# Down-projection weights of 32 experts asked for by ScalarE on its own hardware DMA queue, instead of by SyncE

## What was changed

The body of SyncE keeps only the two gate/up halves of the next expert. ScalarE gets a function that waits for the same two semaphores (down matmuls of the slot's previous expert, and of its extra tiles) and asks for the down weights on its own hardware queue. It calls it once ahead of the loop, for expert 3, behind all its work for the experts 0 to 2, and then at the end of the body of each expert e, for expert e+1, behind the gate exponentials of e. The special order for e = 4, 5 and 30 is gone.

```diff
@@ sp_experts
             def body(it, u, e):
 
-                def next_down():
-                    p, n = slot_before(e)
-                    eng.wait_ge(first.down, p + 2)
-                    stand_alone(eng)
-                    eng.wait_ge(more_.down, n + 1)
-                    stand_alone(eng)
-                    load_down(u, e)
-                down_first = isinstance(e, int) and (e == NE - 2 or e in (U + 1, U + 2))
-                if down_first:
-                    next_down()
                 if not (isinstance(e, int) and e == NE - 1):
                     next_gate_up(after(it, u)[1], e + 1)
-                if not down_first:
-                    next_down()
@@ act_experts
+            def next_down(u, e):
+
+                p = e - U
+                at = KEPT_AT + (FIRST[p] if isinstance(e, int) and e < 2 * U else p)
+                src = ov_first[0:1, at:at + 1] if isinstance(e, int) else ov_first[0:1, bass.ds(at, 1)]
+                n = eng.value_load(src, min_val=0, max_val=NOV)
+                eng.wait_ge(first.down, p + 2)
+                stand_alone(eng)
+                eng.wait_ge(more_.down, n + 1)
+                stand_alone(eng)
+                eng.dma_start(wdn[u], A["w_down"][bass.ds(e, 1)].rearrange("o p a n -> (o p) a n")).then_inc(w_dn[u], 16)
+
             def body(it, u, e):
...
                 gate_exp(tiles[u], first, u, e)
                 more_rows((u + 1) % U, e)
+                if not (isinstance(e, int) and e == NE - 1):
+                    next_down(after(it, u)[1], e + 1)
...
             hidden_out(tiles[2], first, 2)
             for e in range(1, U):
                 more_rows(e - 1, e)
+            next_down(0, U)
             experts(eng, body)
             hidden_out(tiles[LAST[1]], first, NE - 1)
```

## The program it belongs to

```python
def expert_block(args):
    xb, e = args                       # rows of the tokens of expert e, 1024 wide
    hid = jax.nn.silu(xb @ w_gate[e]) * (xb @ w_up[e])     # 1024 -> 512
    return hid @ w_down[e]                                  # 512 -> 1024
...
contrib = (ys[dest] * sw[:, None]).astype(h.dtype)
out = jnp.zeros((m, d), h.dtype).at[stok].add(contrib)
```

## Baseline

| what | value |
|---|---|
| time before, median of 3 runs | 1387.43 us (1385.04 to 1387.83) |
| the profiled execution: its time, its span | 1388.69 us, 1387.0 us |
| mean granted TensorE clock | 0.973 |
| TensorE matmul busy / ScalarE busy, share of the span | 92% / 25% |
| hardware queue q1 (all of SyncE's transfers) | 285.12 MB, 52.4% of 16 engines' span |
| gate/up requests: count, size, issue to landing | 62, 2048 KB, 27.0 us |
| down requests: count, size, issue to landing | 32, 2048 KB, 30.3 us |
| chain that ended last | PE 67%, DMA 16% (13% waits for w_down), DVE 9% |
| gate/up matmuls of one expert, down matmuls of one expert (chain) | 7.02 us, 3.58 us |
| from the end of a tile's gate/up matmuls to its turned hidden activations in SBUF (chain, 996.64 to 1001.08) | 4.4 us |
| gather of token rows with the DMA engines partly free (chain, at 869.41) | 3.04 us |

### One profiled run, no edit

The page is one execution under the profiler, slowest core; times in us unless marked ns, Lnnn a source line. Parts: engine busy times, 40 slices in busy tenths (PEclk is TensorE's granted clock), DMA queues, the critical chain, the costliest instruction groups (busy, mean ns, idle before and its releaser), DMA issues.

```text
span 1387.0 us, 20749 instructions
## 1 busy us (share of the span) xinstructions
PE 1280.7 (92%) x7392; PEld 638.6 (46%) x7393; DVE 612.6 (44%) x1058; ACT 351.2 (25%) x759; POOL 160.1 (12%) x278
## 2 busy tenths in 40 slices
PE   4989999998999999999999999999999987898886
PEld 1446666566854444554445555433333322333222
DVE  1477787874213343349686625312222212122115
ACT  1322332421135442221467510101111101111012
POOL 4011111102020000000000001411122211121110
PEclk9999999999999999999999999999999999899999
DMA  9172534330173110014212384789999999999995
GB/s 372 63 259 72 185 121 168 138 108 17 48 234 102 46 46 0 0 66 152 61 53 115 138 341 191 270 340 400 396 374 418 401 406 422 408 405 408 413 397 215
DMA packets 40570, 304.00 MB, mean 219 GB/s; under 512 B 7980, under 2 KB 8132, under 8 KB 22944
## 3 DMA queue, kind: packets, MB, share of 16 engines
q1 hardware_dynamic: 31952, 285.12, 52.4%
q0 software_dynamic: 8528, 17.67, 4.0%
HBM read 299.49 MB, written 13.75 MB: 226 GB/s over the span
## 4 chain that ended last, share of the span: by engine, by line
PE 67%; DMA 16%; DVE 9%; ACT 3%; issue 3%; POOL 2%; DVEq 0%; SPq 0%; ACTq 0%; POOLq 0%
PE bank L885 19%; DMA arena<-in_w_down 13%; PE bank L2986 10%; PE bank L816 8%; PE bank L3004 7%; PE bank L931 3%; PE bank L993 2%; PE bank L2971 1%; PE bank L1007 1%; DMA arena<-in_ada_w 1%; PE bank L1232 1%; PE bank L1176 1%; DVE side L1518 1%; PE bank L1153 1%; PE bank L920 1%
## 5 line engine op out<-in xcount | busy, mean ns | idle before, releaser
L885 PE MATMUL bank<-hT,arena 128*128 128x512 f32 x656 | 290.8, 598 | 0.0
L2986 PE MATMUL bank<-arena,hT 128*64 128x512 f32 x1012 | 230.8, 606 | 16.9 <-DMA arena<-in_w_gu 16.9
L885 PEld LDWEIGHTS bank<-hT,arena 128*128 128x128 f32 x656 | 123.3, 191 | 147.4 <-issue 144.1
L2986 PEld LDWEIGHTS bank<-arena,hT 128*64 128x64 f32 x1012 | 72.0, 139 | 155.6 <-issue 134.1
L3004 PE MATMUL bank<-arena,yT 128*64 128x512 f32 x512 | 124.3, 630 | 14.0 <-DMA arena<-in_w_down 12.2
L3174 DVE TENSOR_SCALAR hT<-hT 128x256 f32<-128x256 f32 x32 | 9.4, 295 | 249.0 <-ACT hT L3112 249.0
L816 PE MATMUL bank<-arena,yT 128*128 128x512 f32 x256 | 116.1, 608 | 2.4 <-DVE yT L1778 2.3
L3112 ACT ACTIVATE hT<-bank 128x256 f32<-128x256 f32 x32 | 12.3, 384 | 264.8 <-PE bank L2986 264.8
L816 PEld LDWEIGHTS bank<-arena,yT 128*128 128x128 f32 x256 | 48.6, 194 | 61.1 <-issue 57.3
L931 PEld LDWEIGHTS bank<-arena 64*64 64x64 f32 x1856 | 60.1, 136 | 26.1 <-issue 12.2
L3004 PEld LDWEIGHTS bank<-arena,yT 128*64 128x64 f32 x512 | 36.2, 143 | 77.3 <-issue 61.4
(11 more groups left out here) (498 smaller groups left out, 1672.1 us busy)
## 6 DMA issues: line engine op xcount, KB each, us to landing
arena<-in_w_gu SPq DMA_DIRECT2D x62, 2048.0 KB, 27.0
arena<-in_w_down SPq DMA_DIRECT2D x32, 2048.0 KB, 30.3
arena<-in_w_in SPq DMA_DIRECT2D x53, 512.0 KB, 3.6
arena<-in_ada_w SPq DMA_DIRECT2D x24, 1024.0 KB, 5.4
arena<-in_w_ada SPq DMA_DIRECT2D x8, 1024.0 KB, 9.5
arena<-in_w_out SPq DMA_DIRECT2D x8, 1024.0 KB, 9.0
arena<-in_w_ada SPq DMA_DIRECT2D x8, 512.0 KB, 7.2
arena<-expert_rows SPq DMA_DIRECT2D x4, 1024.0 KB, 8.8
```

The lines of the kernel that those rows point to most:

```text
L885: last = T.matmul(bank[0:rows, :], w[:, k, 0:rows], hT[:, k, :], start=k == 0, stop=k == KD - 1)
L2986: last = T.matmul(banks[1 + ub][MT * h:MT * h + MT, :], tile.xT[:, k, :], weights[:, :, 256 * h:256 * h + 256], start=k == 0, stop=k == KD ...
```

## On the chip

Change in run time: +0.89%.

The changed kernel took 1396.49 us (median of 7 runs, 1394.52 to 1404.76) against 1386.64 us before (median of 7, 1384.26 to 1387.83). The ratio is 1.0089, with a 95% interval of 1.0065 to 1.0113: slower, by about 10 us. The profiled execution took 1396.18 us, with a span of 1394.5 us.

The account below looks back on a forecast made before the run. The prediction took the weight stream on the DMA engines as the bound (0.99 busy at 400 GB/s) and summed 1387 + 6 (start) + 5 (end) to about 1398 us, range 1387 to 1407 us.

Parts of the forecast that it names:

- The weight stream is the bound; count idle DMA time and what follows the last bytes.: Weight stream, 900 to 1346 us: DMA engines 0.99 busy, so idle time and work following the last bytes decide.
- The first down requests come about 28 us later and leave a gap: +6 us.: Start: nothing asked for from 900 to 912 us; 4 MiB move 10 us later, existing gaps return 4 us: +6 us.
- At the end gate/up of expert 30 becomes the last thing waited for: 8 us later against the stream, 3 us given back.: End: the scatter waits behind gate/up of expert 30, 8 us later; a faster scatter may return 3 us: +5 us.
- The steady state is the same 6 MiB per expert: nothing.: Steady state: each expert still moves the same 6 MiB, so no cost.
- The request costs ScalarE nothing.: ScalarE: a request takes well under 1 us in a 12 us period, and ScalarE is 25% busy: no cost.
- The other side: two queues feed the engines better.: Rival: 412 GB/s instead of 400 over 446 us gives back 13 us, ending at 1385 or 1382 us; faster 0.12.

## Looking back

### Why the prediction was right, and which of its steps were not

The time came out as forecast: about 10 us slower (1396.49 against 1386.64 us, ratio 1.0089), where 1398 us was predicted. That the total agrees so closely is in part luck, as the points below show.

The main cause is the queue of its own, through the order of the weight stream near its end: there the down weights pass gate/up weights that were asked for before them, so that gate/up of the last experts lands later, with half of its matmuls (3.65 us), the gate chain (4.4 us) and the down matmuls (3.65 us) still to come. The numbers that show it: with the down weights on the second queue but asked for about as early as before, the kernel was still slower by 0.96% (0.74 to 1.18); with nothing but those of the last four experts moved there, it was slower by 0.96% (0.77 to 1.15), as much as the whole change; and with all from expert 3 on moved and asked for in time, taking those four off the second queue again brought the cost down to 0.35% (0.22 to 0.48).

In the changed kernel itself a second cause stands beside it, the late requests. Of the 11.7 us by which the down matmuls of expert 30 came later there, 7.6 us are additional idle time of the DMA engines (4.7 us of it net from the late start, 2.9 us from later on) and only 4.1 us are the order. No run took the order alone out of the changed kernel with its requests left late, so how much each is worth there is read from this split and not shown by a run.

Point by point:

- **"The weight stream is the bound; count idle DMA time and what follows the last bytes."** This held, up to TensorE's clock, which a wait of some 4 us brought down for the next 16 matmuls (1.7 us on the path in the run with only the last four on the second queue). The DMA engines were 0.99 busy before.
- **"The first down requests come about 28 us later and leave a gap: +6 us."** Right in its sign and nearly in its size. The request moved from 897 to 925.5 us, the engines' share from 900 to 912 us fell from 1.02 to 0.33, 8.1 us were lost up to 85 us behind the first expert and 3.4 us came back: +4.7 us. Those 3.4 us did not come back where the prediction had them, from 910 to 930 us (0.74 busy before, 0.69 after), but in a gap from 1000 to 1020 us (0.88 before, 1.00 after). On one queue, with only the requests for experts 3 to 5 made late, the kernel was 6.4 us slower (0.45%, 0.30 to 0.61).
- **"At the end gate/up of expert 30 becomes the last thing waited for: 8 us later against the stream, 3 us given back."** The mechanism is right, and the runs that moved only the last four experts' requests show it; the sizes were off. The prediction took all of expert 31's 6 MiB, 15 us, to follow the down weights of 30 in the kernel before. In the trace the DMA engines already fell from 0.86 busy (1344 to 1350 us) to 0.42 (1350 to 1360 us), so only about 8 us of work were left behind the landing at 1345.8 us (0.86 of 4.2 us and 0.42 of 10 us), and the loss against the stream was 4.1 us. From the start of those down matmuls to the first addition it was 18.3 us before and 17.0 us after: 1.3 us given back, not 3. The scatter did get faster (it landed after 5.8 us instead of 7.8), but the chain of the changed kernel no longer goes through it: the last part of gate/up of expert 31 landed at 1366.62 us, and VectorE, which takes the gate of 31 ahead of the additions, was through with it only at 1371.2 us and began the additions at 1372.54 us.
- **"The steady state is the same 6 MiB per expert: nothing."** This step failed. With the second hardware queue in use the gathers of token rows on GpSimd's queue slowed from 9.4 to 13.3 us, TensorE stood 10.22 and 8.97 us for two of them where it had stood 4.15 us once, and 2.9 us of idle DMA time appeared past 165 us behind the first expert. With the down weights of experts 3 to 27 on the second queue, asked for in time, and those of the last four off it, 0.35% (0.22 to 0.48) was left; TensorE stood 9.80 and 10.49 us for gathers there, and idle DMA time was 4.0 us above that of before. That the gathers are all of the 0.35% is not shown. The term put at nothing (2.9 us) and the end put too high (5 us, against 4.1 - 1.3 = 2.8 us) nearly cancelled, which is luck.
- **"The request costs ScalarE nothing."** Right: 0.35 us each, and ScalarE is 25% busy before and after.
- **"The other side: two queues feed the engines better."** Not seen. The changed kernel moved 391 GB/s from 900 to 1346 us against 400, and in stretches where the engines were full the figures are the same (408 against 404 GB/s from 1070 to 1120 us, 410 against 414 from 1120 to 1170 us). The Trainium skill, DMA: Bandwidth & Descriptors, section "Issuing engines are not separate DMA queues", says that requests from different engines end on the same 16 DMA engines and interleave, and that a second issuer saves issue time only. The trace agrees: the same rate in full stretches.

That the down weights pass the others is seen in their landing: 15.3 us, while a gate/up half takes 24.4 us from its request. The Trainium skill, DMA: Bandwidth & Descriptors, section "Queues, rings and completion order", has each DMA engine take turns between the queues with work for it, packet by packet. That fits: 2 MiB on the one queue against several halves of 2 MiB waiting on the other get a share well above their part of the bytes.

What does not add up, and stays open: a late start alone costs 0.45%, the end on the second queue alone 0.96%, the rest of the second queue 0.35%, and all together only 0.89%. Part of that is visible. Where the requests are late, the early gap leaves more work in the queue, so that the gap near 1000 us of before (0.88 busy) is filled; with the start put back on SyncE and the rest left late, only 0.27% came back, because 6.8 us of idle time opened up there. How the late requests soften the order at the end was not taken apart by a run. The traces suggest one way: in the changed kernel the down weights of experts 30 and 31 were asked for only at 1341.12 and 1353.23 us, when gate/up of 30 had all but landed (1346.3 us) or had landed, so they hardly passed it; with only the last four on the second queue they were asked for at 1325.02 and 1338.35 us, and gate/up of 30 landed at 1350.2 us. The end also can't be cured by its last two requests: with those of experts 30 and 31 back on SyncE the kernel still took 1398.13 us, since gate/up of 29 and 30 had fallen back by then.

### What to carry to other kernels

When loads for one consumer are split over two queues, ask not for the rate but for the order: the small stream overtakes the large one, and at the end of a bandwidth-bound stretch the last bytes to land should be those with the least work behind them (down weights with 3.7 us of matmuls, not gate/up weights with 12 us of chain). Read it in the waits: when idle time moves from one weight tensor to another and the GB/s stay the same, the order has changed (400 GB/s both times with only the last four moved, and 12.3 us slower). And a request moved to another engine's program comes when that engine gets to it; look at the first few, where the queue is still short and each late one leaves the DMA engines idle.

### What the runs showed of the hardware that was not expected

- A second busy hardware queue slowed the small indirect gathers on the software queue: 9.4 us to 13.3 us from issue to landing (12.4 to 13.8 us in every run with the second queue in use throughout, 9.4 to 9.7 us in those with one queue or with only four requests on the second), and the scatters from 8.2 to 11.0 us.
- The 16 DMA engines do not run dry together: at the end of the stream of the kernel before their mean share fell over some 14 us, 0.86 from 1344 to 1350 us and 0.42 from 1350 to 1360 us, though no further weights were asked for after 1329.6 us.
- Late requests on the one queue cost at least as much (1402.37 us, 1.0102 to 1.0145) as late requests on the second (1396.49 us, 1.0065 to 1.0113). TensorE's waits for down weights were 43.7 us on the one queue and none on the second, where it waited 24.7 us for gate/up: a queue of its own hides lateness from the late stream at the expense of the others.
- A wait of some 4 us cost TensorE time behind it as well: 16 matmuls that take 3.65 us took 6.45, 6.44 and 5.35 us behind waits of 3.92, 3.91 and 4.04 us, at a granted clock of 0.66, 0.66 and 0.83 of full speed in the 10 us around them: for part of that time the clock stood at the lower of its two levels. Behind waits of 1.57 and 1.21 us at the end of the kernel before they took 3.65 us, at 1.00; but behind one of 1.43 us at 1309.91 us they took 5.31 us.
